# Twelve fp32 products of a tile of ones taken out ahead of the first key products

## The edit

The call of `warm_up`, its definition and its constant go. Each of its twelve products multiplied the 128x128 tile of ones by the same tile repeated twice, 256 columns, in fp32. Nothing else is changed.

```diff
-WARM_UPS = 12
...
-            def warm_up():
-
-                pe.wait_ge(consts_set, 2)
-                for _ in range(WARM_UPS):
-                    pe.matmul(ps[:, 7, 0:2 * P].rearrange("p (a n) -> p a n", a=2), ones[:, :],
-                              ones[:, :].rearrange("p (a n) -> p a n", a=1).to_broadcast([P, 2, P]), start=True, stop=True)
-
...
-            warm_up()
             first_keys()
```

## What the kernel has to compute

```python
h = rmsnorm(x, norm1_g[layer])
proj = h @ w_in[layer]
aq, ak, av, gq, gk, gv, gr, glr, ga, gb = jnp.split(proj, IN_SPLIT_POINTS, axis=-1)
```

## Baseline

| | before |
|---|---|
| time, median of 3 runs | 421.5 us (420.47 to 422.27) |
| the profiled execution's own time | 421.16 us |
| its span, slowest core | 419.4 us |
| spans of the 8 cores | 417.8 to 419.4 us |
| TensorE products busy (PE) | 408.0 us, 97% |
| VectorE busy (DVE) | 330.2 us, 79% |
| ScalarE busy (ACT) | 286.5 us, 68% |
| PE in the chain that ended last | 84% |
| first key product starts | 10.38 us |

### One profiled run, no edit

The page is one execution under the profiler, slowest core; times in us unless marked ns, Lnnn a source line. Parts: engine busy times, 40 slices in busy tenths (PEclk is TensorE's granted clock), DMA queues, the critical chain, the costliest instruction groups (busy, mean ns, idle before and its releaser), DMA issues.

```text
span 419.4 us, 5862 instructions; the slowest of 8 cores (417.8 to 419.4 us)
## 1 busy us (share of the span) xinstructions
PE 408.0 (97%) x2166; PEld 343.3 (82%) x2166; DVE 330.2 (79%) x459; ACT 286.5 (68%) x417; POOL 27.7 (7%) x40
## 2 busy tenths in 40 slices
PE   8999999999989999999999999999999999999994
PEld 6978998886768878888889888998887788888883
DVE  0769798899789888978846685626999998999875
ACT  3755768887658868658954565636687968876854
POOL 1340000000023021100000020000000000000001
PEclk9999999999999999999999999999999999999998
DMA  7999997892030005518999999836999999999941
GB/s 180 317 323 336 338 316 253 271 273 81 2 106 14 1 9 193 202 32 277 315 319 256 339 301 332 270 131 182 290 331 339 337 319 316 332 341 338 310 177 51
DMA packets 28028, 99.05 MB, mean 236 GB/s; under 512 B 3456, under 2 KB 3584, under 8 KB 28000
## 3 DMA queue, kind: packets, MB, share of 16 engines
q1 hardware_dynamic: 27216, 96.62, 72.0%
q0 software_dynamic: 784, 2.07, 1.7%
HBM read 98.15 MB, written 0.52 MB: 235 GB/s over the span
## 4 chain that ended last, share of the span: by engine, by line
PE 84%; DVE 7%; ACT 3%; DMA 3%; SPq 1%; issue 1%; ACTq 0%; DVEq 0%
PE ps L661 13%; PE ps L615 10%; PE ps L617 9%; PE ps L616 9%; PE ps L1093 8%; DVE wbuf L1619 5%; PE ps L854 4%; DMA raw<-wstream 3%; PE ps L1107 2%; PE ps L672 2%; PE ps L1210 2%; PE ps L1212 2%; PE ps L1211 2%; PE ps L1058 2%; PE ps L638 2%; PE ps L640 2%
## 5 line engine op out<-in xcount | busy, mean ns | idle before, releaser
L1619 DVE TENSOR_TENSOR wbuf<-raw,wbuf 128x1024 fp32r<-128x1024 f32 (+1 forms) x166 | 197.4, 1236 | 30.7 <-ACT wbuf L1246 30.0
L1246 ACT ACTIVATE wbuf<-raw 128x1024 fp32r<-128x1024 f32 (+1 forms) x166 | 164.8, 1049 | 17.8 <-DMA raw<-wstream 8.6
L615 PE MATMUL ps<-wbuf,h_hi 128*128 128x512 f32 x168 | 66.1, 393 | 0.0
L617 PE MATMUL ps<-wbuf,h_lo 128*128 128x512 f32 x168 | 65.5, 390 | 0.0
L616 PE MATMUL ps<-wbuf,h_hi 128*128 128x512 f32 x168 | 65.5, 390 | 0.0
L615 PEld LDWEIGHTS ps<-wbuf,h_hi 128*128 128x128 f32 x168 | 31.6, 188 | 6.7 <-DVE h_lo L2034 0.5
L617 PEld LDWEIGHTS ps<-wbuf,h_lo 128*128 128x128 f32 x168 | 31.5, 188 | 6.7
L616 PEld LDWEIGHTS ps<-wbuf,h_hi 128*128 128x128 f32 x168 | 31.6, 188 | 6.2
L661 PE MATMUL ps<-ht_hi,wbuf 128*128 128x512 f32 x128 | 34.4, 391 | 0.0
L1093 PE MATMUL ps<-at_hi,wbuf 128*128 128x512 f32 (+2 forms) x112 | 31.7, 367 | 0.0
L661 PEld LDWEIGHTS ps<-ht_hi,wbuf 128*128 128x128 f32 x128 | 24.0, 188 | 5.3
(11 more groups left out here) (305 smaller groups left out, 771.6 us busy)
## 6 DMA issues: line engine op xcount, KB each, us to landing
raw<-wstream SPq DMA_DIRECT2D x158, 512.0 KB, 11.1
xt_raw<-xt SPq DMA_DIRECT2D x8, 512.0 KB, 14.3
raw<-xblk SPq DMA_DIRECT2D x8, 512.0 KB, 13.6
v_raw<-wv SPq DMA_DIRECT2D x4, 512.0 KB, 11.9
x_raw<-x3t SPq DMA_DIRECT2D x4, 256.0 KB, 9.0
rope<-c_rope POOLq DMA_DIRECT2D x1, 640.0 KB, 4.0
x<-xown SPq DMA_DIRECT2D x1, 512.0 KB, 12.6
gain_sb<-gain SPq DMA_DIRECT2D x1, 512.0 KB, 14.3
```

The source lines that it names most:

```text
L615: pe.matmul(dst, x_hi[:, k, :], w_lo[:, kk, :], start=first, stop=False)
L617: mm = pe.matmul(dst, x_lo[:, k, :], w_hi[:, kk, :], start=False, stop=last)
L1246: act.activation(rounded_or_low[WHI[u]][:, 0:in_halves(u)], raw[RAW[u]][:, 0:in_halves(u)], ACT.Copy)\
L1619: dve.tensor_tensor(rounded_or_low[RAW[u]][:, cols], raw[RAW[u]][:, cols], rounded_or_low[WHI[u]][:, cols].bitcast(F32), ALU.subtract).the ...
```

## A guess before measuring

The prediction took TensorE to bound the kernel from the values v1 on. A 3.1 us lag in the keys, less 1.3 us of waits, left some 1.8 us: 421.5 + 1.8 = 423.3 us, range 421.5 to 425.3 us.

## On the chip

About level: a run takes 0.33% more time than it did.

| | before | after |
|---|---|---|
| time, median of 23 runs each | 421.35 us | 422.93 us |
| ratio, 95% interval | | 1.0033 (1.0022 to 1.0043) |
| the profiled execution's own time | 421.16 us | 422.47 us |
| its span, slowest core | 419.4 us (core 5) | 420.7 us (core 7) |
| first key product, first product of v1 on that core | 10.38, 23.69 us | 11.70, 25.07 us |

What follows compares the result with a forecast made beforehand.

Steps and rivals of the forecast that it cites:

- The products of ones delay nothing themselves: Before the keys: TensorE idles 0.67 us for the first rounded weights anyway, so removing the products frees no time.
- The key products run slow for 6 us and lose 3.1 us: In the keys: from a cold start at 10.38 us TensorE does 24 products instead of 48, 3.1 us behind.
- a clock that rises sooner under the dense key products: In the keys: a named way to the other side, with the kernel ending unchanged at 421.4 us; no separate chance.
- Later waits in the keys take back 1.3 us: In the keys: waits of 0.84 us at 17.23 and 0.46 us at 23.69 absorb 1.3 us of the lag.
- The sum: Whole kernel: values v1 begin some 1.8 us later, and 421.5 + 1.8 gives 423.3 us.
- The lag is carried to the end: From v1 on: TensorE bounds the kernel, so little of the 1.8 us lag is met by later data waits.

## Afterwards

### Why the prediction was close, and where it was off

The forecast was 423.3 us in a range of 421.5 to 425.3; measured were 422.93 us, 0.33% above before. The main cause of the outcome is the one it named, with a condition that it did not name. Without the products of ones TensorE meets the key products (the first products of weights and tokens) at 1.2 GHz, and on a core whose first data lands late no later wait takes the loss back before the values v1, the next stage. On the slowest core the first of them stand 0.234 us apart and the later ones 0.120 us, and the 96 take 13.37 us where 11.5 would do. With only four products of ones, placed directly ahead of the keys, a core whose data came just as late (first key product at 11.46 against 11.70 us) ended at 419.4 instead of 420.7 us, 1.1 us of it by the pace, and the kernel's ratio to before was 0.9981 (0.9947 to 1.0014). With twelve products narrowed to 16 columns the keys ran slow again; in that trace no core was late, and its slowest span was 419.7 us, no longer than the longest with the full ones. As far as the traces show, it takes both, the slow pace and a late core; how much of the 1.4 us there would be without late cores was not separated.

- *The products of ones delay nothing themselves.* Held where it matters: 7.2 us less work on TensorE brought nothing. On cores whose data came early they did hold the keys up, by 0.2 us on one (8.57 us where its data allowed 8.34) and by 0.7 us at most in the first two traces with the twelve.
- *The key products run slow for 6 us and lose 3.1 us.* The mechanism was right and the size was off, partly by what the forecast named against itself, a clock that rises sooner under the dense key products. The 6 us were taken from when the passes of ones grew shorter on the slowest core, which was the latest of eight: 6.2 us after the first product there, 2.9 to 6.1 us on the others. The key products turned fast after about 4 us on the slowest core, and the loss was 1.85 us against 96 fast products, 1.36 us against the 12.01 us that they took beside their waits on the slowest core before. In two traces of the kernel after, the way from the first key product to v1 was 12.9 to 13.8 us, so the loss was 1.4 to 2.3 us. The pitch (0.25 forecast, 0.234 and then 0.214 measured) was nearly right. The Trainium skill, page "TensorE: Matmul & The Clock Gate", Part 1, says that the monitor behind the clock runs free of the kernel's start, so that the point of the rise differs from run to run. The trace agrees: on 16 cores the rise came 2.9 to 5.1 us after the first key product.
- *Later waits in the keys take back 1.3 us.* In the mean over the cores this was about right: the idle time in the keys fell from 1.05 to 0.06 us, v1 began 0.14 us later, and the mean core of that trace lost next to nothing (over many executions, 31 without the products and 73 with them, the mean span is 0.6 us longer). But the forecast took the same core for the slowest before and after, with its first key product at 10.38 us. The core that set the time was another: its first key product came at 11.70 us, the rest of its weights were ready, and it had no wait to shorten.
- *The sum.* Between the two slowest cores v1 moved by 1.38 us, from 23.69 to 25.07: 1.32 by the later first product, 1.36 by the products at the slow pace, less 1.30 of waits. The forecast had 0, 3.1 and 1.3. A loss that was sized too large stood in for a late start that was not foreseen, and that the sum of 1.8 us came near the measured 1.4 is in part luck.
- *The lag is carried to the end.* Held: from v1 to the end of the span it is 395.7 us on the slowest core before and 395.6 us after, and on all 8 cores after 395.3 to 395.9 us. TensorE is busy for 40.00 of 40.00 us from 60 to 100 us in both.
- *What was not seen.* On some cores SyncE's issue at 2.56 us takes 2.0 to 2.9 us and the first key product comes after 11.2 us. This was on 4 of 16 cores in two traces of the kernel after, and on none of 24 in three traces with all twelve products; with six products it was on 2 of 8, with four on 3 of 8, with twelve narrow ones on none. Whether the change makes late cores more frequent is open, and so is why the issue is stretched. The counts are small, and with six products TensorE does the same as before at the time of that issue, and two cores were late all the same. That late cores alone do not make the loss is shown by the kernel with four products. What is shown of their part is a count of long spans: over 420.5 us are 32 of 248 cores without the products of ones and 19 of 584 with them, and 1 of 56 with four placed late.

### What to carry to other kernels

Products whose result nobody reads can be worth their place: judge them by the spacing of the first useful products behind them, not by the idle time that they fill. Six full products that ended 2 to 5.5 us ahead of the work left it slow, and four that were released by the first landed input could not be told from twelve from the start by their time (ratio 0.9981, 0.9947 to 1.0014). Where the time is that of the slowest of several cores, ask for each wait that would absorb a loss whether it also exists on the core whose data comes last.

### What was not expected of the hardware

On the slowest core of the kernel after, the granted clock in the tables reads 1.00 in the stretch with products 0.234 us apart and in that with 0.120 us. The trace's own entries of the clock begin there at 15.75 us, with the step of the spacing; ahead of the first entry the table shows 1.00, at whichever of its two levels TensorE runs. Behind it the column does show the level. With six products of ones ending at 6.56 us it reads 0.50 from 11.30 to 16.40 us, where 24 key products take 5.10 us, 0.21 us each.

TensorE can also fall back while it is at work. The timeline of TensorE in the kernel before, on core 7, where 1.79 us without a product lie ahead of the first key product, and the table of the same core:

```profile
9.96 1.22 PE L727 MATMUL ps<-h_hi,wbuf 128*128 128x256 f32 x8 [1.79 <-ACT wbuf L1246]
11.02 1.82 PE L727 MATMUL ps<-h_lo,wbuf 128*128 128x256 f32 x8
12.64 2.91 PE L727 MATMUL ps<-h_hi,wbuf 128*128 128x256 f32 x16
```

```profile
9.96:11.10 1.14, 1.14 (x9) 1.14 (x10) 1.14 (x2) 0.88 (x3) 0.00 (x0) 1.00 1.02 404
11.20:14.40 3.20, 3.20 (x17) 3.20 (x17) 2.78 (x5) 2.43 (x4) 1.26 (x3) 0.50 0.93 127
14.60:23.07 8.47, 8.47 (x73) 8.47 (x73) 4.90 (x5) 5.67 (x8) 5.07 (x5) 1.00 0.96 313
```

The first 8 are (11.02 - 9.96) / 8 = 0.13 us apart, the next 8 (12.64 - 11.02) / 8 = 0.20 us: the slow pace came back after work had been taken up again, and the granted clock reads 0.50 from 11.20 to 14.40 us.

One issue by SyncE, of the same 512 KB load at the same moment, 2.56 us, took between 0.43 and 2.87 us from core to core.
